# Diagonal blocks of the delta rule's systems go through a table of blocks in memory

### What does this kernel compute?

```python
def gated_delta_rule_chunked(q, k, v, g, beta):
    ...
    k_beta = k * beta[..., None]
    v_beta = v * beta[..., None]
    decay = jnp.exp(jnp.where(tril, g[..., :, None] - g[..., None, :], -jnp.inf))
    lower = jnp.where(strict, jnp.einsum('bhnid,bhnjd->bhnij', k_beta, k) * decay, 0.0)
    a_mat = lower + jnp.eye(C, dtype=f32)
    u = lax.linalg.triangular_solve(a_mat, v_beta, left_side=True, lower=True, unit_diagonal=True)
    w = lax.linalg.triangular_solve(a_mat, k_beta * jnp.exp(g)[..., None], left_side=True, lower=True, unit_diagonal=True)
    qk = jnp.einsum('bhnid,bhnjd->bhnij', q, k) * decay

    def step(S, inp):
        q_c, k_c, u_c, w_c, g_c, qk_c = inp
        v_new = u_c - jnp.einsum('bhcd,bhde->bhce', w_c, S)
        o = ...
        S = ...
        return S, o
    ...
```

### What was edited?

`delta_keys` no longer writes zeros to memory. After each head's store of `low` it stores the head's diagonal blocks as well, in four transfers, to a table `low_blocks` that has the order of `squares`. `attention` loads `squares` from it in one transfer, and stores the inverted blocks in one transfer to a second table `inv_blocks`. `delta_values` clears `inv_t` by a memset of VectorE (head 0) and one of GpSimd (heads 1 to 7), and then loads the blocks into its diagonal, in four transfers for head 0 and four for the others, where it had loaded whole heads in four groups. The weight loads between those transfers keep their order. The end of attention no longer waits for 32 stores, and waits there for the stores of `lows`.

```diff
--- before.py
+++ after.py
@@ -327,7 +327,7 @@
         self.conv_w, self.gdn_norm_w = sb("conv_w", [P, GH, 3, TAPS]), sb("gdn_norm_w", [P, 1])
         self.key_scale, self.state_scale = sb("key_scale", [P, GH, TB]), sb("state_scale", [P, GH, TB])
         self.decay_le, self.exp_run = sb("decay_le", [P, GH, OWN]), sb("exp_run", [P, GH, OWN])
-        self.s_lows, self.s_zeroed = ctx.enter_context(self.nc.semaphore("lows_stored")), ctx.enter_context(self.nc.semaphore("inverses_zeroed"))
+        self.s_lows, self.s_low_blocks = (ctx.enter_context(self.nc.semaphore(n)) for n in ("lows_stored", "low_blocks_stored"))
 
     def open_low(self, ctx):
 
@@ -836,7 +836,7 @@
         s_g_in, s_g_split, s_g_proj, s_g_ab, s_g_turned, s_g_dve, s_g_act, s_g_sums = (
             sem("gates_" + n) for n in ("in", "split", "projected", "copied", "turned", "dve", "act", "sums"))
         s_run_rows, s_run_kept, s_log_run = sem("run_rows"), sem("run_rows_kept"), [sem(f"log_runs_loaded{r}") for r in range(2)]
-        s_strict, s_zero_tile = sem("strict_mask"), sem("zero_tile")
+        s_strict = sem("strict_mask")
         s_copied, s_conv, s_tanh, s_y = (sem(n) for n in ("copied", "conv", "tanh", "silu"))
         s_turned, s_sums, s_sum, s_inv_norm, s_cols = (sem(n) for n in ("turned", "square_sums", "sums_plus_eps", "inv_norms", "columns"))
         s_exp_run, s_diff, s_exp, s_masked, s_le = (sem(n) for n in ("run_exp", "log_decay", "decay_exp", "decay_masked", "decay_le"))
@@ -891,9 +891,6 @@
             sp.dma_start(core.gdn_norm_w[:, :], dram["gdn_norm_w"]).then_inc(s_params, 16)
             core.load_unit(sp, KEY0 + RAW + 1)
 
-            sp.wait_ge(s_zero_tile, 1)
-            zeros = decay[:, 1, :].unsqueeze(1).to_broadcast([P, GH, T])
-            sp.dma_start(dram["inverses"].rearrange("h p t -> p h t"), zeros).then_inc(core.s_zeroed, 16)
             sp.wait_ge(s_run_rows, 1)
             sp.dma_start(dram["run_rows"], run_rows).then_inc(s_run_kept, 16)
             sp.wait_ge(s_run_kept, 16)
@@ -903,6 +900,10 @@
             def keep_low(h):
                 sp.wait_ge(s_low, h + 1)
                 sp.dma_start(dram["lows"][h], core.low[:, :]).then_inc(core.s_lows, 16)
+                for b in range(SQUARES):
+                    cols = slice(b * SQUARE, (b + 1) * SQUARE)
+                    sp.dma_start(dram["low_blocks"][b, TB * h:TB * (h + 1), :, :].rearrange("n k i -> k n i"),
+                                 blocks(core.low[cols, :])[:, :, cols]).then_inc(core.s_low_blocks, 16)
 
             for h in range(GH):
                 sp.wait_ge(s_y, h + 1)
@@ -1134,8 +1135,6 @@
             def decays(h):
 
                 wait_runs(dve, h)
-                if h == 1:
-                    dve.wait_ge(core.s_zeroed, 16)
                 d = decay[:, h % 2, :]
                 chain.link(dve.tensor_tensor(blocks(d), blocks(log_run[:, h % 2, :]), over_columns(column(G_RUN, h)), ALU.subtract))
                 dve.tensor_scalar(d, d, 0.0, None, ALU.min).then_inc(s_diff, 1)
@@ -1164,13 +1163,13 @@
                 if h:
 
                     dve.wait_ge(core.s_lows, 16 * h)
+                    dve.wait_ge(core.s_low_blocks, 16 * SQUARES * h)
                 for n in range(TB):
                     ins = dve.scalar_tensor_tensor(out=chunk(core.low, n), in0=chunk(KK_PS, n), scalar=core.key_scale[:, h, n:n + 1],
                                                    in1=chunk(decay[:, h % 2, :], n), op0=ALU.mult, op1=ALU.mult)
                 ins.then_inc(s_low, 1)
 
             dve.memset(pre[:, 0:PAD], 0.0).then_inc(s_pads, 1)
-            dve.memset(decay[:, 1, :], 0.0).then_inc(s_zero_tile, 1)
             dve.wait_ge(s_g_split, 1)
             dve.tensor_tensor(wg_parts[:, :, 1, :], wg[:, :, :], wg_parts[:, :, 0, :].bitcast(F32), ALU.subtract).then_inc(s_g_split, 1)
             lower(PIECES)
@@ -1290,16 +1289,6 @@
         def unit(s, u):
             return ATT0 + 2 * s + u
 
-        def block_rows(h, b):
-
-            first = TB * (SQUARES * h + b)
-            return squares[first:first + TB, :, :]
-
-        def block_source(table, h, b):
-
-            rows = table[h][b * SQUARE:(b + 1) * SQUARE, :].rearrange("k (n i) -> n k i", n=TB)
-            return rows[:, :, b * SQUARE:(b + 1) * SQUARE]
-
         SK_PS, SV_PS = bank[:, 1, :], [bank[:, 2 if s else 0, :] for s in range(SH)]
         Z_PS = bank[:, 3, 0:TB * OWN].rearrange("p (b n) -> p b n", b=TB)
         AFTER_PS = bank[:, 3, TB * OWN:2 * TB * OWN].rearrange("p (b n) -> p b n", b=TB)
@@ -1321,20 +1310,16 @@
             sp.dma_start(norm_w[:, :], dram["att_norm_w"]).then_inc(s_params, 16)
             core.load_unit(sp, LOADED)
             core.load_unit(sp, LOADED + 1)
-            sp.wait_ge(core.s_lows, 16 * GH)
-            for h in range(GH):
-                for b in range(SQUARES):
-                    sp.dma_start(block_rows(h, b), block_source(dram["lows"], h, b)).then_inc(s_blocks, 16)
+            sp.wait_ge(core.s_low_blocks, 16 * SQUARES * GH)
+            sp.dma_start(squares[:, :, :], dram["low_blocks"].rearrange("b q k i -> (b q) k i")).then_inc(s_blocks, 16)
             for c in range(LOADED + 2, VAL0 + RAW):
                 core.load_unit(sp, c)
 
             sp.wait_ge(s_steps, LAST_STEP)
-            sp.wait_ge(core.s_zeroed, 16)
-            for h in range(GH):
-                for b in range(SQUARES):
-                    sp.dma_start(block_source(dram["inverses"], h, b), block_rows(h, b)).then_inc(s_kept_inverses, 16)
+            sp.dma_start(dram["inv_blocks"].rearrange("b q k i -> (b q) k i"), squares[:, :, :]).then_inc(s_kept_inverses, 16)
             sp.wait_ge(s_params, 16)
-            sp.wait_ge(s_kept_inverses, 16 * GH * SQUARES)
+            sp.wait_ge(core.s_lows, 16 * GH)
+            sp.wait_ge(s_kept_inverses, 16)
 
         @block.tensor
         def _(pe):
@@ -1534,7 +1519,7 @@
                 dve.wait_ge(s_arg, s + 1)
                 dve.tensor_tensor(z[:, LAST, :], z[:, LAST, :], not_before[:, :], ALU.add).then_inc(s_arg_masked, 1)
                 if s == 0:
-                    dve.wait_ge(s_blocks, 16 * GH * SQUARES)
+                    dve.wait_ge(s_blocks, 16)
                 invert_blocks(10 * s + 1, min(10 * s + 11, SQUARE - 1))
             norm(SH - 1)
             weigh(SH - 1)
@@ -1591,8 +1576,8 @@
         keys_in, ends = (tile[:, :, :].rearrange("p i (h t) -> p i h t", t=T) for tile in (core.w_hi_raw, core.w_lo_raw))
 
         s_chain, s_zero, s_mask, s_masks = sem("dve_chain"), sem("zeroed"), sem("mask_filled"), sem("mask_cut")
-        s_inverses, s_lows_in, s_keys_in = [sem(f"inverses_loaded{r}") for r in range(4)], sem("lows_loaded"), [sem(f"keys_loaded{r}") for r in range(2)]
-        s_copied = sem("copied_v")
+        s_inverses, s_lows_in, s_keys_in = [sem(f"inverses_loaded{r}") for r in range(2)], sem("lows_loaded"), [sem(f"keys_loaded{r}") for r in range(2)]
+        s_copied, s_clear = sem("copied_v"), [sem(f"inverses_cleared{r}") for r in range(2)]
         s_conv, s_tanh, s_y = ([sem(f"{n}_{x}") for x in "qkvz"] for n in ("conv", "tanh", "silu"))
         s_q_rows, s_q_turned, s_z_rows, s_z_turned = (sem(n) for n in ("q_rows_copied", "q_turned", "z_rows_copied", "z_turned"))
         s_squares, s_ssq, s_sum, s_inv_norm = sem("q_squares"), sem("q_square_sums"), sem("sums_plus_eps"), sem("inv_norms")
@@ -1676,7 +1661,10 @@
             eng.dma_start(low_t, dram["lows"][h]).then_inc(s_lows_in, 16)
 
         def load_inverses(eng, first, stop, signal):
-            eng.dma_start(inv_t[:, first:stop, :], dram["inverses"][first:stop].rearrange("h p t -> p h t")).then_inc(signal, 16)
+            for b in range(SQUARES):
+                rows = slice(b * SQUARE, (b + 1) * SQUARE)
+                square = inv_t[rows, first:stop, :].rearrange("k h (n j) -> k (h n) j", n=TB)[:, :, rows]
+                eng.dma_start(square, dram["inv_blocks"][b, TB * first:TB * stop, :, :].rearrange("q k i -> k q i")).then_inc(signal, 16)
 
         @block.sync
         def _(sp):
@@ -1691,17 +1679,16 @@
                 for c in units:
                     core.load_unit(sp, c)
 
+            load_lows(sp, 0)
+            sp.wait_ge(s_clear[0], 1)
             load_inverses(sp, 0, 1, s_inverses[0])
-            load_lows(sp, 0)
             load(VAL0 + RAW)
-            load_inverses(sp, 1, 2, s_inverses[1])
-            load_inverses(sp, 2, 4, s_inverses[2])
+            sp.wait_ge(s_clear[1], 1)
+            load_inverses(sp, 1, GH, s_inverses[1])
             sp.dma_start(core.keys[:, :, :], dram["peer_keys"].rearrange("p (s k) -> p s k", s=2)).then_inc(core.s_keys, 16)
             sp.dma_start(core.ln1_columns[:, :, :].rearrange("p i k -> p (i k)"), dram["ln1_columns"]).then_inc(core.s_ln1, 16)
             mixed = [unit(head, U_W) for head in MIXED]
-            load(*range(VAL0 + RAW + 1, VAL0 + RAW + 3))
-            load_inverses(sp, 4, GH, s_inverses[3])
```

(10 more changed lines are left out.)

### What does the profiler show before the change?

The page is one execution under the profiler, slowest core; times in us unless marked ns, Lnnn a source line. Parts: engine busy times, 40 slices in busy tenths (PEclk is TensorE's granted clock), DMA queues, the critical chain, the costliest instruction groups (busy, mean ns, idle before and its releaser), DMA issues. The chain is left out here.

```text
span 1038.9 us, 10102 instructions; the slowest of 8 cores (1017.4 to 1038.9 us)
## 1 busy us (share of the span) xinstructions
PE 787.5 (76%) x3590; PEld 508.5 (49%) x3590; DVE 606.8 (58%) x1222; ACT 253.3 (24%) x562; POOL 240.5 (23%) x202
## 2 busy tenths in 40 slices
PE   2898999999899989999999989943444453535445
PEld 2685777777687756666755489710111010101111
DVE  5973466662455133555343448767676768586556
ACT  3585355544133212211121031101010101010000
POOL 1000111223232300000000017662424243343200
PEclk9899899999999999999998999977666666766767
DMA  9827566723412246353999949999999999999995
GB/s 279 278 93 219 190 198 223 198 96 119 166 41 81 61 163 238 132 211 133 299 330 331 333 189 320 322 344 336 338 331 336 338 336 338 333 333 346 331 359 192
DMA packets 55651, 255.36 MB, mean 246 GB/s; under 512 B 14224, under 2 KB 18608, under 8 KB 27056
## 3 DMA queue, kind: packets, MB, share of 16 engines
q0 software_dynamic: 18432, 134.23, 37.9%
q1 hardware_dynamic: 32992, 117.07, 33.5%
q10 hardware_dynamic: 4176, 3.41, 1.4%
HBM read 245.23 MB, written 9.45 MB: 245 GB/s over the span
## 5 line engine op out<-in xcount | busy, mean ns | idle before, releaser
L2369 PE MATMUL bank<-w_raw,mixes 128*64 128x512 f32 x144 | 92.4, 795 | 109.2 <-ACT mixes L2427 79.6
L421 PE MATMUL bank<-act_hi,w_hi 128*128 128x512 f32 x384 | 157.3, 410 | 0.9 <-PEq L253 0.9
L421 PE MATMUL bank<-act_lo,w_hi 128*128 128x512 f32 x384 | 153.1, 399 | 0.0
L421 PE MATMUL bank<-act_hi,w_lo 128*128 128x512 f32 x384 | 152.6, 397 | 0.0
L2369 PEld LDWEIGHTS bank<-w_raw,mixes 128*64 128x64 f32 x144 | 23.4, 177 | 177.0 <-ACT mixes L2427 91.4
L2524 DVE SCALAR_TENSOR_TENSOR act_hi_raw<-act_hi_raw,h 128x2048 f32<-128x2048 f32 x28 | 64.1, 2291 | 50.2 <-DMA act_hi_raw<-in_peer_u,expert 50.1
L421 PEld LDWEIGHTS bank<-act_hi,w_hi 128*128 128x128 f32 x384 | 73.2, 191 | 19.8 <-issue 5.0
L421 PEld LDWEIGHTS bank<-act_hi,w_lo 128*128 128x128 f32 x384 | 73.2, 191 | 16.2 <-issue 0.2
L421 PEld LDWEIGHTS bank<-act_lo,w_hi 128*128 128x128 f32 x384 | 73.3, 191 | 15.2 <-issue 1.0
L2369 PE MATMUL bank<-w_hi_raw,mixes 128*64 128x512 f32 x56 | 38.9, 846 | 51.5 <-ACT mixes L2427 37.1
L2588 POOL DMA_INDIRECT w_raw<-in_peer_v,expert x36 | 52.6, 1461 | 78.8 <-DVE acc L2540 43.6
(11 more groups left out here) (377 smaller groups left out, 1441.0 us busy)
## 6 DMA issues: line engine op xcount, KB each, us to landing
w_raw<-in_w_out SPq DMA_DIRECT2D x13, 1024.0 KB, 15.0
w_raw<-in_w_mem_kv SPq DMA_DIRECT2D x8, 1024.0 KB, 12.3
w_raw<-in_w_keys SPq DMA_DIRECT2D x8, 1024.0 KB, 10.9
w_raw<-in_w_queries SPq DMA_DIRECT2D x8, 1024.0 KB, 8.1
w_raw<-in_w_att SPq DMA_DIRECT2D x8, 1024.0 KB, 7.2
w_raw<-in_w_values SPq DMA_DIRECT2D x8, 1024.0 KB, 7.6
w_raw<-in_w_delta_queries SPq DMA_DIRECT2D x8, 1024.0 KB, 5.7
w_raw<-in_w_delta_gates SPq DMA_DIRECT2D x8, 1024.0 KB, 8.8
```

The source lines that it names most:

```text
L421: mm = pe.matmul(out, w, x, start=(m == 0), stop=(m == SPLIT_MM - 1))
L2369: mm = pe.matmul(bank[0:OWN, 4 + d, :], mixes[:, e % RING, :], cols(V_PLACES[e % V_SLOTS][0], d), start=False, stop=(e == STEPS - 1))
```

### What were the times without the change?

| | |
|---|---|
| time, median of 3 runs | 1038.09 us (1034.64 to 1051.6) |
| the profiled execution's own time | 1040.7 us |
| its span, slowest core (core 6) | 1038.9 us |
| spans of the 8 cores | 1017.4 to 1038.9 us |
| mean granted TensorE clock, cores 0 to 3 / 4 to 7 | 0.887 / 0.883 |
| busy: PE, PEld, DVE, ACT, POOL | 787.5, 508.5, 606.8, 253.3, 240.5 us |
| 239 to 366 us (attention): PE, DVE busy | 118.07, 49.71 us |
| 366 to 470 us (most of delta_values' steps): PE, DVE busy | 101.34, 48.27 us |
| 640 to 1039 us (experts): PE busy, DMA share | 198.73 us, 0.96 |

### Did it help?

New time over old: 0.9963, so close to no change.

| | before | after |
|---|---|---|
| time, median | 1037.05 us (10 runs, 1033.96 to 1051.6) | 1033.17 us (10 runs, 1029.46 to 1104.55) |
| ratio of after to before, 95% interval | | 0.9963 (0.9945 to 0.9982) |
| profiled execution: time, span of its slowest core | 1040.7, 1038.9 us | 1034.17, 1032.3 us |
| packets, MB moved by DMA on that core | 55651, 255.36 | 54194, 252.20 |

The kernel became 0.37% faster, which is 3.8 us. A difference of this size can't be read from one core: the cores of one execution lie 14 to 22 us apart. The next table therefore takes, on each of the eight cores of a profiled execution, the time between two fixed instructions, and gives the median of the eight.

What follows compares the result with a forecast made beforehand. TensorE, busy almost throughout the changed stretch, was taken as the bound, so only its stops count. Gains of 7 us less charges of 1.7 us, about 5 us, gave 1033 us, between 1027 and 1040.

Steps and rivals of the forecast that it cites:

- The closing barrier: End of attention: with one store instead of 32, TensorE's 4.35 us idleness shrinks to about 1.0 us, 3.3 us gained.
- TensorE's stop at the start of attention: Start of attention: one load of whole 4 KB rows replaces 32 and removes the stop, 3.7 us gained.
- The two terms together: Attention: the stops at its start and its closing barrier, 3.7 us and 3.3 us, together 7 us gained.
- That the two gains add: Attention: 3.7 us at its start and 3.3 us at its end were summed to 7 us.
- The price of the last head's four block stores: Barrier into attention: four stores at 0.37 to 0.63 us each hold it 1 to 1.5 us longer.
- The step that failed: Block stores in delta_keys: charged only as the last head's four, holding the barrier into attention 1 to 1.5 us longer.
- Head 0's inverse: Stage after attention: it comes 2 us later, mostly hidden by query matmuls until 371.4 us; 0.5 us charged.
- The other heads' inverses: Stage after attention: they have a whole head's step to arrive in; nothing charged.
- the late ones that would have made the kernel slower: Stage after attention: heads 1 to 7 late, TensorE stands over 7 us, about 1045 us; slower by over 2% 0.02.
- the sum was 7 less 1.7: Whole kernel: 7 us gained in attention less 1.7 us of charges, about 5 us faster.
- The removed zeros: 2 MB of zeros no longer written, where TensorE hardly waits: no gain given.
- the two charges: Barrier into attention held 1 to 1.5 us longer, and 0.5 us for head 0's later inverse; 1.7 us in all.

Runs made afterwards that it cites:

- the storing half alone: Against the kernel before: only one store of inverted blocks, cleared tiles, no zeros; 32 block loads kept in partition order; ratio 0.9952 (0.9933 to 0.997).

### Why was the prediction right, and which of its terms were off?

The forecast was 1033 us (1027 to 1040) and the measured time 1033.17 us, a gain of 3.8 us where about 5 us were reckoned. That the two times agree to 0.2 us is luck: the forecast started from 1038.09 us, the median of three runs, and the kernel before took 1037.05 us over ten. The main cause of the gain is the barrier that ends the attention stage. Before, 32 scattered stores of the inverted blocks were issued for 20 us and ended after TensorE, which stood idle 4.2 to 4.9 us; with one store the idleness is 0.95 us, and the time from attention's last turned output to the next stage fell from 6.35 to 3.0 us. With that half of the change alone (one store, cleared tiles, no zeros through memory) the kernel took 0.9952 (0.9933 to 0.997) of the time before, and all of the change together 0.9963 (0.9945 to 0.9982).

- The closing barrier, reckoned at 3.3 us: right. 3.35 us were measured at the median of the cores.
- TensorE's stop at the start of attention, which came from 32 scattered loads of the blocks and was reckoned at 3.7 us: right in kind, too large in size. 3.7 us was read from the slowest core. Over the eight cores the stop was none, 3.8, 1.4, 1.8, 1.1, 3.3, 3.7 and 1.7 us, and the stretch that holds it became 1.75 us shorter at the median; 0.75 us more came in the rest of attention. The two terms together, 7 us, measured 6.25 us.
- That the two gains add: right in the stretches. The half that stores each head's blocks to a table and loads them in one transfer (the loading half), alone and with the 32 stores of the inverses in the order of the partitions, shortened attention by 3.0 us, the storing half alone by 3.8 us, and both by 6.25 us; in the whole time the loading half alone shows no gain, 1.0006 (0.9979 to 1.0033). The first gain depends on the stores coming sooner by as much. When each of the 32 stores jumped 32 partitions from the last, they took 2 us longer, TensorE stood 5.9 to 7.4 us at the closing barrier, attention was only 0.35 us shorter and the kernel slower, 1.0031 (1.0012 to 1.0049). Time won ahead of a barrier counts only if the last to arrive there also comes sooner.
- The price of the last head's four block stores at the barrier into attention, 1 to 1.5 us: 0.85 us measured. The prediction's own 0.37 to 0.63 us for each of the four make 1.5 to 2.5 us; they were issued in 1.86 us, and not all of that reached TensorE. With these four stores issued behind the barrier the 0.85 us were gone.
- The step that failed: the extra stores of each head's diagonal blocks in `delta_keys` were charged for their issue at that barrier alone, and nothing for their landing. They land late, up to 14.0 us, and VectorE, which writes all heads' matrices to the one tile `low`, waited up to 8.3 us in all for it on one core; the stretch became 1.15 us longer at the median and 3.7 us on that core. With two tiles in turn the stretch was back at 104.4 to 104.5 us on every core, with stores that still took up to 14.4 us. This wait was readable ahead: the diff adds it, to a tile that is written every 15 us.
- Head 0's inverse, the first that TensorE needs in `delta_values`, 2 us later and mostly hidden behind the query matmuls that lasted until 371.4 us, 0.5 us: 0.25 us measured, but not for that reason. The inverse did come 1.9 us later behind the barrier. The matmuls that were to hide it took 3.6 us where they had taken 5.3 us, since the shorter stop ahead of them left the clock at full speed, and TensorE waited 1.8 us at the median for the inverse, where it had never waited. The regained clock and the new wait nearly cancel. The other heads' inverses were in time on all cores; the late ones that would have made the kernel slower didn't come.

So the sum was 7 less 1.7, and came out as 6.25 less 2.25. The place of the gain was read rightly from the waits. The missed wait (1.15 us) and the two gains together (0.75 us less than reckoned) make 1.9 us; the two charges, 0.6 us smaller than reckoned, bring the difference to 1.3 us. The removed zeros have no gain that can be seen, though they were never removed alone: with them gone and `delta_keys` otherwise as before, the stage took 104.4 us between the first and the last scaled keys, as before.

The Trainium skill, page "DMA: Bandwidth & Descriptors", section "Specifications", names 512 B as the least size for transfers at full rate. No run here changed the size of the pieces alone; what the trace shows is that, beside four more stores a head in 128-byte pieces, the weights landed in 14.2 us instead of 8.3 us, while the 16 DMA engines were hardly busier (below). The Trainium skill, the same page, section "Rules for kernel authors", advises to join many small transfers into one large. That held for the 32 loads and the 32 stores of 16 KB, whose 20 us of issue became 0.43 us, but making the joined table cost 32 small stores elsewhere, and that half alone showed no gain.

### What carries over to other kernels?

Take a change apart by the barrier or the wait that each part can move, and ask of each part who is then the last to arrive. Before adding a transfer out of a tile, look at how soon the tile is written again, and charge the landing with other traffic in flight, not the issue; a second tile took the whole of that cost out of its stretch here. When a stop goes, the work behind it can run at a higher clock, and what that work had hidden comes to light: here the first inverse. With eight cores out of step, read a stop on all of them: the slowest core had 3.7 us of it, the median 1.75 us.

### What did the runs show of the hardware that was not expected?

A stop of TensorE can cost more than its length, because the granted clock can fall behind it. Core 5 of the kernel before, around the stop of 3.3 us (window; busy us and instructions of PE, PEld, DVE, ACT, POOL; granted clock, DMA share, GB/s):

```profile
267.00:272.00 5.00, 1.73 (x6) 1.25 (x6) 3.09 (x12) 0.84 (x3) 0.69 (x1) 0.76 0.76 320
272.00:277.00 5.00, 5.00 (x15) 3.88 (x14) 1.51 (x7) 2.36 (x3) 1.80 (x1) 0.55 0.00 0
277.00:282.00 5.00, 5.00 (x34) 4.49 (x33) 0.53 (x2) 0.00 (x0) 2.77 (x1) 1.00 0.02 3
```

In the 5 us behind the stop the granted clock was 0.55, so for most of them at the lower level, 1.2 GHz, and then full again, 2.4 GHz. The same core needed 87.4 us from its first to its last turned output, and 84.5 us without the stop: some 2.9 us more, almost a second stop, though TensorE was idle 0.2 us in that stretch either way. Not every stop did this. On the four cores whose stop was 1.8 to 3.8 us the clock fell, and the stretch took 85.9 to 87.4 us; on the four with none to 1.7 us it stayed full, and the stretch took 84.5 to 84.6 us.

At the barrier that closes attention the first eight query matmuls (128x512 each) took 5.25 us behind 4.35 us of idleness in the kernel before (core 6), and 3.62 us behind 0.95 us in the kernel after, on the same core:

```profile
355.07 3.62 PE L448 MATMUL bank<-w_raw,act_own 128*67 128x512 f32 x8 [0.95 <-PEq L253]
```

The granted clock over the 5 us from the barrier on, before and then after (same columns as above):

```profile
366.00:371.00 5.00, 4.79 (x8) 1.56 (x9) 0.77 (x2) 2.40 (x2) 0.85 (x4) 0.66 0.76 243
```

```profile
355.00:360.00 5.00, 3.85 (x10) 1.29 (x11) 1.21 (x3) 2.39 (x2) 3.87 (x5) 1.00 0.48 126
```

On the eight cores the eight matmuls took 5.0 to 6.6 us before and 3.6 us on all of them after. So the barrier's stop of 4.3 us had cost some 1.7 us more in the matmuls behind it; the wait for head 0's inverse took that back.

Small stores slowed the transfers around them with hardly more DMA busy time. Core 1, 190 to 205 us, before and then after:

```profile
190.00:205.00 15.00, 15.00 (x75) 11.29 (x74) 9.92 (x22) 7.81 (x23) 2.96 (x3) 1.00 0.67 202
```

```profile
190.00:205.00 15.00, 12.93 (x56) 9.44 (x55) 9.69 (x20) 6.57 (x14) 2.94 (x3) 0.89 0.72 210
```

The share and the rate are nearly the same, 0.67 and 0.72, 202 and 210 GB/s, while the weights' landing between 128 and 205 us went from 8.3 to 14.2 us. With the change in place but without the block stores it was 7.3 us on this core, so it is these stores that delay the weights; where in the queue the time goes was not separated. The second row also shows TensorE's stop behind the late tile: 12.93 us busy, clock 0.89.

And the order of small transfers counts: 32 stores out of 128 partitions took 19.6 us in the order of the partitions (two kernels, 19.3 to 20.2 us over the cores) and 21.8 us when each jumped 32 partitions from the last (20.7 to 22.1 us), from first to last issue, median of the cores. The cause was not looked into.
